# Blocks of four in the order of two interleaved row gathers, and a sum placed by its step

### What is the reference?

```python
def expert_block(args):
    xk, ik, gk = args
    act = gelu(einsum('nd,ned->ne', xk, u_tab[ik]))          # ik: 128 experts per token
    return einsum('ne,ned->nd', gk * act, v_tab[ik])
...
x = x + gt2 * peer_ffn(h2, peer_wq, peer_keys, peer_u, peer_v)
```

### What does the change do?

In a mixed stretch the rows are sorted by blocks of four, so that the order v u v u v u v u becomes v v v v u u u u. The sum of four tokens was placed at the second v step behind its fourth row (in a mixed stretch four steps of the walk); it is now placed two steps of the walk behind that row, whatever those steps are. Nothing else is touched: buffers, matmuls, dots and the mixers' share of the order stay.

```diff
-                rows = [(lo + (1 - lo) * (n + 1) / b.n, i, which, b, n) for i, (which, b, lo) in enumerate(phase) for n in range(b.n)]
-                walked += [row[2:] for row in sorted(rows, key=lambda row: row[:2])]
+                rows = [(lo + (1 - lo) * (n // 4 + 1) / (b.n // 4), i, n, which, b) for i, (which, b, lo) in enumerate(phase) for n in range(b.n)]
+                walked += [(which, b, n) for _, _, n, which, b in sorted(rows, key=lambda row: row[:3])]
...
+            due = {}
+            for step, (which, b, n) in enumerate(walked):
+                if which == "v" and not b.sample and n % 4 == 3:
+                    due.setdefault(step + LAG, []).append((b, n // 4))
...
-                        turned = [r for r in range(QUAD) if min(4 * r + 3 + LAG, b.n - 1) == t]
-                        for r in turned:
-                            pe_.wait_ge(diag_ready, 1).then_inc(diag_ready, -1)
-                            for j in range(4):
-                                g = b.of_row[4 * r + j]
-                                pe_.wait_ge(gathered[g % GR], landed(g))
+                    for b, r in due.get(step, []):
+                        pe_.wait_ge(diag_ready, 1).then_inc(diag_ready, -1)
+                        for j in range(4):
+                            g = b.of_row[4 * r + j]
+                            pe_.wait_ge(gathered[g % GR], landed(g))
...
```

More of the change, by code:

```diff
@@ L2614, in pe @@
                             pe_.transpose(ps[6][:, 0:P], b.AV, ident).then_inc(weights_turned, 1)
-                        turned = [r for r in range(QUAD) if min(4 * r + 3 + LAG, b.n - 1) == t]
-                        for r in turned:
-                            pe_.wait_ge(diag_ready, 1).then_inc(diag_ready, -1)
-                            for j in range(4):
-                                g = b.of_row[4 * r + j]
-                                pe_.wait_ge(gathered[g % GR], landed(g))
-                            for i in range(2):
-                                for j in range(4):
[L2623 to L2626, removed]
+                    for b, r in due.get(step, []):
[3 more added lines that the diff above has]
+                            pe_.wait_ge(gathered[g % GR], landed(g))
+                        for i in range(2):
+                            for j in range(4):
+                                last = pe_.matmul(ps[6 + i][j * QUAD:(j + 1) * QUAD, :], DR[:, r % NDR, j, :],
+                                                  G_[b.of_row[4 * r + j] % GR][:, i * GBLK:(i + 1) * GBLK], start=(r == 0), stop=(r == QUAD - 1))
+                                if i == 1:
+                                    last.then_inc(freed_by_pe, 1)
                     yield
```

### Where does the old version spend its time?

How to read it: one execution, slowest core, us unless ns; L and a number is a source line. 1 busy time by engine, 2 the same in 40 slices (tenths; PEclk the granted TensorE clock), 3 DMA queues, 4 the chain that set the end, 5 groups by cost and what they waited for, 6 DMA issues and landing times. The chain is left out here.

```text
span 4697.2 us, 42885 instructions
## 1 busy us (share of the span) xinstructions
PE 2739.4 (58%) x12606; PEld 1478.6 (31%) x12606; DVE 2531.7 (54%) x5538; ACT 659.7 (14%) x1783; POOL 2285.5 (49%) x2244
## 2 busy tenths in 40 slices
PE   6946878756364575464565647566656332336566
PEld 2523553235233341351242315333433020102221
DVE  1236356639745438695544567844544787563302
ACT  1123110011221110112101111132011000000100
POOL 0036200046565557564645665655556655555563
PEclk8966978778577787685677868767878655567675
DMA  5434345479888899997869999978789999999995
GB/s 206 172 92 143 99 135 175 149 212 383 311 303 286 303 341 406 371 394 285 299 244 347 368 351 390 369 260 294 263 315 367 347 343 325 340 381 377 385 382 175
DMA packets 557825, 1372.44 MB, mean 292 GB/s; under 512 B 67034, under 2 KB 258787, under 8 KB 556396
## 3 DMA queue, kind: packets, MB, share of 16 engines
q0 software_dynamic: 306176, 1107.44, 63.2%
q1 hardware_dynamic: 232988, 245.48, 15.7%
q10 hardware_dynamic: 18432, 16.79, 1.1%
HBM read 1357.75 MB, written 11.95 MB: 292 GB/s over the span
## 5 line engine op out<-in xcount | busy, mean ns | idle before, releaser
L2484 POOL DMA_INDIRECT arena<-in_peer_v_dram,arena x1056 | 1063.0, 1007 | 1025.7 <-PE banks L2623 709.3
L2484 POOL DMA_INDIRECT arena<-in_peer_u_dram,arena x1056 | 1074.3, 1017 | 969.9 <-POOLq L2475 462.1
L2623 PE MATMUL banks<-arena 128*32 128x512 f32 x4096 | 751.2, 869 | 623.2 <-DMA arena<-in_peer_v_dram,arena 576.4
L2535 DVE CUSTOM_DVE_ANT_0 arena<-arena 128x1024 f32<-128x1024 f32 (+1 forms) x456 | 555.6, 1225 | 831.3 <-DMA arena<-in_peer_u_dram,arena 827.9
L2535 DVE CUSTOM_DVE_ANT_0 arena<-arena,banks 128x1024 f32<-128x1024 f32 x600 | 708.5, 1217 | 235.5 <-DMA arena<-in_peer_u_dram,arena 219.5
L2623 PEld LDWEIGHTS banks<-arena 128*32 128x32 f32 x4096 | 152.3, 139 | 1073.0 <-issue 1070.5
L823 PE MATMUL banks<-arena 128*128 128x256 f32 (+1 forms) x1024 | 247.9, 403 | 23.8 <-PEq L813 23.8
L2199 POOL DMA_INDIRECT arena<-in_cache_sb_k_dram,arena x64 | 83.8, 1309 | 332.5 <-POOLq L2192 305.6
L823 PEld LDWEIGHTS banks<-arena 128*128 128x128 f32 x1024 | 204.6, 203 | 68.1 <-issue 36.9
L650 PE MATMUL banks<-arena 128*9 128x512 f32 x384 | 187.5, 647 | 28.6 <-PEq L648 16.1
L817 PE MATMUL banks<-arena 128*128 128x264 f32 (+1 forms) x768 | 176.1, 391 | 11.5 <-PEq L813 11.5
(11 more groups left out here) (356 smaller groups left out, 3932.0 us busy)
## 6 DMA issues: line engine op xcount, KB each, us to landing
arena<-in_w_in_dram SPq DMA_DIRECT2D x52, 1024.0 KB, 13.5
arena<-in_w_ada_dram SPq DMA_DIRECT2D x24, 2048.0 KB, 9.9
arena<-in_w_out_dram SPq DMA_DIRECT2D x24, 1024.0 KB, 12.3
arena<-in_peer_wq_dram SPq DMA_DIRECT2D x24, 1024.0 KB, 15.4
arena<-in_peer_u_dram,arena POOLq DMA_INDIRECT x1056, 7.5
arena<-in_peer_v_dram,arena POOLq DMA_INDIRECT x1056, 6.4
arena<-in_cache_sb_k_dram SPq DMA_DIRECT2D x128, 128.0 KB
arena<-in_cache_sb_v_dram SPq DMA_DIRECT2D x128, 128.0 KB
```

Of the source, the lines that this page charges most:

```text
L2484: pool_.indirect_dma_start(G_[g % GR][0:b.parts, :], None, tables[0 if which == "u" else 1], bass.IndirectOffsetOnAxis(ap=rows_of, axis=0) ...
L2535: vec.tensor_tensor_reduce(row, row, h, 1.0, 0.0, ALU.mult, ALU.add, b.AV[0:b.parts, n:n + 1]).then_inc(freed_by_dve, 1)
L2623: last = pe_.matmul(ps[6 + i][j * QUAD:(j + 1) * QUAD, :], DR[:, r % NDR, j, :], G_[b.of_row[4 * r + j] % GR][:, i * GBLK:(i + 1) * GBLK], ...
```

### How long did it take before?

| | before |
|---|---|
| median of 3 runs | 4696.33 us (4687.05 to 4712.55) |
| profiled execution, time / span | 4698.94 us / 4697.2 us |
| PE busy | 2739.4 us (58%) |
| DVE busy | 2531.7 us (54%) |
| POOL busy | 2285.5 us (49%) |
| ACT busy | 659.7 us (14%) |
| DMA moved | 1372.44 MB, mean 292 GB/s |
| gathers of peer_v, of peer_u | 1056 and 1056 |

### What did the forecast say?

The prediction took the twelve buffers, not the DMA engines, to bound the mixed stretches. It counted 48 us in each of the first three and 5 us in the fourth, 149 us in all: 4547 us, range 4420 to 4670 us.

### Faster or slower?

New time over old: 0.9382, so faster.

| | before | after |
|---|---|---|
| median, runs of one session | 4691.69 us (4 runs) | 4405.59 us (4 runs) |
| ratio, 95% interval | | 0.9382 [0.9349, 0.9414] |
| profiled execution, span | 4697.2 us | 4399.0 us |
| DMA moved | 1372.44 MB | 1372.44 MB |

A forecast was written before the change was run, and what follows sets the result against it.

The forecast's parts named there:

- the twelve buffers bind the mixed stretches and not the DMA engines: Mixed stretches: 16 v gathers pass in 60 us at DMA share 0.70, against 48 at 1.02 with v alone.
- GpSimd's waits for sums would mostly go: First mixed stretch: 141.4 us of GpSimd waits should mostly go, and with them most of VectorE's 224.9 us.
- about a third: First three mixed stretches: of the 141 us a stretch that the waits allow, 48 us counted as won in each.
- chains of their own: Mixers on TensorE and VectorE, in fixed order: said to keep part of the waits from being won; no separate size.
- The fourth stretch was given 5 us: Fourth mixed stretch: DMA share already 1.02, so only 5 us counted as gain.
- The floor of 320 us a stretch: Each mixed stretch: 256 gathers at 1.25 us set a floor of 320 us of 480.
- The feared way to a slower kernel: Three mixed stretches: TensorE blocked at sums holds up mixers, its 66.7 us of waits double; about 4896 us, slower 0.08.

### Why the prediction named the cause and missed the size

The main cause is that buffers come free earlier relative to their reuse. Call the lead the number of steps of the fixed order by which a gather is released ahead of its place. In the mixed stretches of the kernel before it was two steps; in blocks, with the sum two steps behind its last row, it is seven. GpSimd's waits for sums in the four mixed stretches fell from 626.6 us to 184.7 (141.4, 166.8, 165.5, 152.9 to 32.8, 40.3, 37.1, 74.5), and the stretches became 340 us shorter. The second to the fourth stretch, before and after:

```profile
POOL arena L2484 <- PE banks L2623: 166.8, 31, 14.8
POOL arena L2484 <- PE banks L2623: 165.5, 31, 15.2
POOL arena L2484 <- PE banks L2623: 152.9, 31, 13.1
```

```profile
POOL arena L2488 <- PE banks L2626: 40.3, 11, 10.1
POOL arena L2488 <- PE banks L2626: 37.1, 11, 10.4
POOL arena L2488 <- PE banks L2626: 74.5, 17, 11.2
```

Four runs tie this to the lead. With blocks kept but the sum put so late that the lead was two steps again, the kernel took 4665.6 us, 0.994 of before. With blocks kept and the sum back at its old rule, which makes the lead three, it took 4580.3 us (0.974). With every engine's order kept but at most nine of the twelve buffers held at a time in those stretches, which makes the lead four, it took 4532.8 us (0.9655), where the change has 0.9382. And the old alternating order with the sum moved up, which gives the same lead of four, took 4523.5 us (0.961). The one with nine buffers decides: in the others the sum's place in TensorE's order moves together with the lead.

TensorE's granted clock (a share of full speed) rose with the change, in the first three mixed stretches from 0.73, 0.71 and 0.72 to 0.77, 0.76 and 0.80. That alone isn't the gain: with blocks and the lead at two again the first stretch also had 0.76, and it took 466 us, against 395 with the change and 485 before. What the clock adds to the rest was not separated.

The prediction said that the twelve buffers bind the mixed stretches and not the DMA engines, and that GpSimd's waits for sums would mostly go. That held, at least for the first three, although it read the DMA share from a low window (0.70; over the whole first stretch it was 0.83). It forecast 4547 us from 4696; 4405.6 us were measured, below its range.

- The step that failed was the share of those waits that would become time: "about a third", 48 us in each of the first three stretches, because TensorE and VectorE also run the mixers with chains of their own. Measured were 89.8, 101.1 and 114.6 us, 102 on average, or 61 to 69% of the waits before. Of the waits themselves 76 to 78% went, and 80 to 89% of what went became time (in the first stretch 89.8 of 108.6 us). In part the base was short too: the 141 us of the first stretch were taken for all, and the second and third had 166.8 and 165.5.
- The mixers' stands had been counted as a limit of their own. In the trace of before they can stand inside the loop that the change cuts. One turn of it in the second mixed stretch: GpSimd, which had stood 4.80 us for a sum until 2374.94 us, issues a gather of peer_u at 2379.18; VectorE stands at its dot until 2385.21; the mixer's instruction behind that dot (L1438) ends at 2388.25; TensorE's matmul of the same mixer (L1410, an inverse in the DeltaNet) has stood 4.20 us for it; the sum is right behind, at 2390.37, and GpSimd stands 8.64 us for that sum, until 2394.26.

```profile
2379.18 0.94 POOL L2484 DMA_INDIRECT arena<-in_peer_u_dram,arena  x1 [0.30 <-issue]
...
2385.21 1.23 DVE L2535 CUSTOM_DVE_ANT_0 arena<-arena 128x1024 f32<-128x1024 f32 x1 [1.64 <-DMA arena<-in_peer_u_dram,arena]
...
2387.56 0.69 DVE L1438 TENSOR_TENSOR arena<-arena 128x512 f32<-128x512 f32 x1
...
2388.39 2.05 PE L1410 MATMUL banks<-arena 128*128 128x128 f32 x8 [4.20 <-PEq L1403]
```

  How much of the mis-sized share such turns make up stays open. The waits at L1410 in the first mixed stretch fell from 33.6 to 8.0 us,

```profile
PE banks L1410 <- PEq L1403: 33.6, 6, 9.5
```

```profile
PE banks L1410 <- PEq L1403: 8.0, 4, 5.4
```

  but that fall is no measure of it, because it doesn't follow the time: with the blocks alone and the sum at its old rule the wait was 30.6 us, with the old order and the sum moved up 5.7 us, in stretches of 453 and 450 us. What is shown is that the same mixers fit into stretches of 394 to 402 us, where 48 us less would have left 437 to 460. The mixers do take a part: of the 132 us by which VectorE's waits for rows fell in the first stretch, about 47 came back as other idle time (an estimate: stretch less busy time less these waits, 20 us before and 67 after).
- The fourth stretch was given 5 us because a window of 60 us in it had a DMA share of 1.02; it gave 34.5. Over the whole stretch (view of stretches; the last three columns are PE clock, DMA share and GB/s) the kernel before and the changed one have:

```profile
3934.00:4420.00 486.00, 223.17 (x953) 67.72 (x954) 262.61 (x362) 28.99 (x99) 260.34 (x256) 0.67 0.97 359
```

```profile
3656.00:4108.00 452.00, 215.06 (x948) 66.00 (x948) 256.53 (x357) 28.20 (x98) 265.96 (x257) 0.69 1.01 385
```

  The rate still rose from 359 to 385 GB/s, and GpSimd had waited 152.9 us for sums there. A share near 1 in one window was taken for a bound of the stretch. It was not wholly wrong: of the 78.4 us by which these waits fell, 39 came back as waits of GpSimd for VectorE's dots (9.1 to 48.1 us).
- Not counted was a give-back: the stretches of peer_v alone, which the change doesn't reorder, became 43.6 us longer in all. In the first, GpSimd's waits for TensorE rose from 15.0 to 26.5 us, the longest from 4.3 to 14.7. It may be that GpSimd, now further ahead, meets TensorE's backlog only there; this was not tested. With at most nine buffers held in the mixed stretches this stretch took 189.2 us, as before (189.6), where the change has 208.1.
- The floor of 320 us a stretch (256 gathers at 1.25 us) was not reached. The stretches also carry the mixers' loads (357 GB/s over 395 us are 141 MB, of which the gathers are 134), and at 395 us the DMA share is already 0.95. With the sum two further steps earlier (a lead of nine) the kernel took 4387.1 us, 0.9346 of before, and the interval overlaps that of 0.9382. The lead hardly binds any more; the DMA engines, at shares of 0.95 to 1.01, are what is left in view, though no run took bytes away to show that they bind.
- The feared way to a slower kernel, TensorE blocked at rows that haven't landed, didn't come: its waits for rows of peer_v fell from 66.7 to 43.8 us in the first stretch. Such waits can grow: in the alternating order with the sum at its fourth row's own step they were 94.3 us. But with a lead of six steps that kernel still took 4478.4 us, faster than before.

### What carries over to other kernels?

In a ring of buffers, count in steps of the fixed order how long a buffer is held: from the first row of a group to the group's use, plus how far that use stands behind its last row. What the ring has beyond that is the lead with which loads can be issued, and rows that are used together should be loaded together, since every step between them is taken from it. And when an engine in a fixed order waits for a late load, the waits behind it in that order can belong to that load as well: follow one turn of the loop in the trace before subtracting them as a limit of their own.

### What did the runs show of the hardware?

A gather in the first mixed stretch of the changed kernel lands a median of 6.3 to 6.4 us after its issue (10.1 to 10.4 at most), as far as the trace has its landing. In the two kernels with a lead of four steps (and the sum two steps behind its last row) a step of that stretch lasted 1.71 and 1.76 us, so the lead was 6.8 to 7.0 us, a little more than the median; and yet they were 2.3 to 2.7 points of the ratio slower than the kernel with seven steps. The median landing doesn't tell the lead that is needed. That late landings and uneven steps set it is likely, but not shown.

From a DMA share of 0.83 to one of 0.95 (the first mixed stretch before and after) the landing lengthened little: the median for rows of peer_u was 6.2 us and then 6.3, for rows of peer_v 5.7 and 6.4. In the fourth stretch, at shares of 0.97 and 1.01, it was longer: 8.4 and 8.8 us for peer_u, 6.8 and 10.7 for peer_v. The latter (least, median, most), before and after:

```profile
DMA to landing us min/median/max: 4.1/6.8/10.3
```

```profile
DMA to landing us min/median/max: 5.8/10.7/18.3
```

The row of a gather on GpSimd, 0.94 us as a rule, isn't the transfer. The Trainium skill, "Perfetto Trace Analysis", section "DMA Instruction — SWDGE (GPSIMD)", says that the profiler ends such an instruction when its descriptors are generated and not when the data has moved. The trace agrees: 0.94 us for the row, 6.3 us to the landing.

The Trainium skill, "DMA: Bandwidth & Descriptors", section "Anatomy of one DMA — SWDGE (gpsimd) path", gives about 2.0 us plus the bytes over 436 GB/s for one transfer, by which 512 KB would take an estimated 3.2 us. Here, with several gathers in flight, the median in the first mixed stretch is about twice that (6.3 us), and the measurement decides.
